# Finding the 256 best keys per query: counting scores against a threshold, bit by bit, instead of taking the best eight 32 times

## The chip, the cores and the metric

The kernel runs on one core of one Trainium2 chip. The metric is the time of one execution on the device, in microseconds (us), less being better. A core has a matrix engine (TensorE, PE in the profile, with its weight loads shown apart as PEld), a vector engine (VectorE, DVE), an engine for activation functions (ScalarE, ACT), a general one (GpSimd, POOL) and one that mostly issues transfers (SyncE, SP). Each runs its own instruction stream in order, and they wait for each other by semaphores.

## The reference, cut to what matters

The program chains three blocks on 1024 positions of width 1024; the change lies in the second. There a sparse attention (`dsa_attention`) scores every key for every query, keeps the best 256 keys that lie at or before the query, and attends over these alone:

```python
dots = einsum('bqhd,bsd->bqhs', qib, k_idx) * idx_scale        # 4 index heads of 64
score = einsum('bqh,bqhs->bqs', wb * w_scale, relu(dots))
score = where(causal, score, -inf)
_, sel = lax.top_k(score, 256)                                 # equal scores: the lower key first
logits = einsum('bqhd,bqkhd->bqhk', qb, gather(k, sel)) * attn_scale
p = softmax(where(valid, logits, NEG));  out = einsum('bqhk,bqkhd->bqhd', p, gather(v, sel))
```

Beside it the block has a second attention (`diff_attention`: the difference of two softmaxes over all earlier keys, four heads), a gated unit, and 24 column groups of gates (3072 columns of `w_in`). Queries go in 8 tiles of 128. In tiles 0 and 1 there are at most 256 keys, so nothing needs to be selected; tile i from 2 to 7 has (i + 1) * 128 keys, 384 to 1024.

## The kernel before, in words

Block 2's mixing stage is `mix2`. Each engine's stream is written by Python generators, one `yield` to a step, and `both(a, b, ratio)` merges two of them: one step of `a`, then `ratio` steps of `b`, and the same on every engine, so that the engines' streams match. The outermost merge (R1 = 2.3) puts the index work ahead: after each index step come 2.3 steps of the rest. The rest is a second merge (R2 = 2.0): after each step of the attentions come two steps "beside", the projections of the gated unit and of the sparse attention and then the gates, whose matmuls TensorE has in plenty.

- Index work (`pe_index2`, `act_index2`, `dve_index2`): for tile i and up to 512 keys at a time, four heads' scores are multiplied (PE), put through Relu into one of two buffers (ACT, L2293) and added up with a weight each (DVE, L2077 and L2079). One step holds all four heads. A causal mask is added (L2088). Then the selection, in 32 steps for a tile: `max` finds the eight best of the row (L2092), `match_replace` overwrites them in a work copy (L2094). After 32 rounds the 256 best are overwritten, and the keys where score and work copy are equal are those not selected (`notsel`, L2098).
- Difference attention (`dve_diff2` and its partners): 8 tiles of 4 heads, numbered D0 to D31 here. PE multiplies two sets of scores; DVE masks each, takes the negated maximum (L2110, L2112) and scales it (L2114); ACT takes the exponential with that as bias (L2310); DVE combines the two (L2127, L2129, L2131); PE turns the result (L368), ACT copies it, PE multiplies by the values.
- Sparse attention (`dve_attend2` and its partners): heads A0 to A31, after D31. From tile 2 on DVE first adds NEG where `notsel` is 1 (L2209), then takes the maximum (L2212). Its scores are emitted two heads ahead, and `selected` holds it back until the tile's selection is emitted; steps beside go on meanwhile.
- POOL splits the weights of every chunk into high and low parts behind ACT (L514, L522).

In this order the last selection step of tile 7 falls after A24. The scores are in one buffer and the selections of the tiles follow one another; DVE's stream is in order, so a pair of selection instructions stands ahead of whatever attention instruction comes next.

Of the kernel before, what the change touches and what calls it, by code (L numbers as in the profile page):

```python
# [9 lines left out]
ALU = mybir.AluOpType  # L10
# [3 lines left out]
I32 = mybir.dt.int32  # L14
# [1696 lines left out]
OFF = [sum(range(1, i + 1)) * 128 for i in range(9)]  # L1711
# [42 lines left out]
def mix2(p, s, c2):  # L1754
# [4 lines left out]
    s.notsel = p.sb(c2, [128, 36 * 128], BF16)  # L1759
    s.rb = [p.sb(c2, [128, 512]) for _ in range(2)]  # L1760
    s.score, s.work = [p.sb(c2, [128, S]) for _ in range(2)]
# [8 lines left out]
    s.m8, s.rms4, s.mx, s.lam = sm[:, 32:40], sm[:, 40:44], sm[:, 44:52], sm[:, 64:66]  # L1770
# [7 lines left out]
    s.kn = s.work[:, :].rearrange("p (t c) -> p t c", c=128)  # L1778
# [94 lines left out]
R1, R2 = 2.3, 2.0  # L1873
# [14 lines left out]
def index_chunks():  # L1888

    return [(i, k0, min(512, (i + 1) * 128 - k0)) for i in range(2, NT) for k0 in range(0, (i + 1) * 128, 512)]  # L1890
# [128 lines left out]
def dve_mix2(p, s, V, Vd, Vf):  # L2019
# [27 lines left out]
    for t in range(NT):  # L2047
        v.tensor_scalar(s.kn[:, t, 0:64], s.kn[:, t, 0:64], s.kmv[:, t, 0:1], s.score[:, t:t + 1],
# [3 lines left out]
    for name, dst in (("cq", s.cqT), ("ck", s.ckT)):  # L2052
        for c in range(2):
            u = s.U[name, c, 0]
            V.wait_ge(*u.full)
            v.tensor_copy(half(dst, c, 0), u.x[:, :]).then_inc(*V.free(u))
# [9 lines left out]

def dve_index2(p, s, V, flags):
# [3 lines left out]
    for i, k0, m in index_chunks():  # L2071
        for h in range(4):
            r, sc, wt = s.rb[n % 2][:, 0:m], s.score[:, k0:k0 + m], s.iw[:, i, h:h + 1]
# [7 lines left out]
            n += 1  # L2081
        yield
        nk = (i + 1) * 128
        if k0 + m < nk:
            continue
        dg = s.score[:, nk - 128:nk]
        V.own()
        v.tensor_tensor(dg, dg, p.tri[:, :], ALU.add).then_inc(*V.step())  # L2088
# [2107 lines left out]
```

## Time and profile before

| what | value |
|---|---|
| time, median of 3 runs | 4049.48 us (4046.31 to 4059.98) |
| the profiled execution's own time | 4041.11 us |
| its span, first to last instruction | 4039.4 us |
| PE busy over the span | 3664.8 us (91%) |
| DVE busy over the span | 1760.8 us (44%) |
| granted TensorE clock, mean | 0.951 of full speed |

The profile is of one execution. A view by stretches gives, for each stretch of the span, how long each engine was busy and the mean clock granted to TensorE (1.00 is 2.4 GHz, 0.50 is 1.2 GHz). A matmul at the lower clock is busy longer, so busy time of PE in a stretch whose clock is below 1.00 holds some lost time too. The view of waits gives an engine's idle time by what ended it. Where a group of instructions has several shapes, its mean mixes them, unless the shapes are kept apart. The names `t` are buffers in SBUF, `pg`, `pss` and `po` are banks of PSUM.

### The profile page before, as it was taken

To read this page: it belongs to the slowest core of one execution; us is meant where nothing else is said; L and a number is where in the kernel's file an instruction comes from. 1 tells how busy PE (TensorE), PEld (TensorE's weight loads), DVE (VectorE), ACT (ScalarE), POOL (GpSimd) and SP (SyncE) were. 2 spreads that over 40 slices of the span, in tenths; PEclk is the share of its full clock that TensorE was granted. 3 is DMA by queue.
4 is the path that set the end of the run, shared out by engine and by line. 5 is a ranking of instruction groups with operands and counts; after the bars stand their busy time and mean duration, and the time that the engine had idled before them with its cause. 6 is when DMAs were issued, how large, how long until landed. Compare 5 with 4: busy or idle time off the path is not lost. (4 is left out here: it accounts for less than half of the span.)

```text
span 4039.4 us, 48769 instructions
## 1 busy us (share of the span) xinstructions
PE 3664.8 (91%) x20616; PEld 2955.0 (73%) x20616; DVE 1760.8 (44%) x3004; ACT 1070.1 (26%) x1983; POOL 644.9 (16%) x527
## 2 busy tenths in 40 slices
PE   6998988878988888898899999999889998899999
PEld 3486555558876656566788889998877886697779
DVE  1003445844077878872433333334644435213422
ACT  3002223233142332223322121113333232141331
POOL 0000000002121101102311111113321112221441
PEclk9999998988898989999999999999999999999999
DMA  6111000022110111112511111111111111111242
GB/s 225 31 32 62 11 21 1 1 94 67 37 32 22 35 40 52 45 44 89 182 53 53 42 53 42 43 53 53 50 39 53 43 47 43 41 50 53 92 147 96
DMA packets 224730, 229.08 MB, mean 57 GB/s; under 512 B 11633, under 2 KB 181761, under 8 KB 224385
## 3 DMA queue, kind: packets, MB, share of 16 engines
q1 hardware_dynamic: 210688, 200.79, 16.0%
q10 hardware_dynamic: 13824, 25.17, 1.6%
q8 instruction: 163, 2.67, 0.3%
q14 instruction: 55, 0.44, 0.0%
HBM read 188.18 MB, written 37.75 MB: 56 GB/s over the span
## 5 line engine op out<-in xcount | busy, mean ns | idle before, releaser
L356 PE MATMUL pg<-t,t 128*128 128x256 f32 (+3 forms) x8024 | 1531.6, 345 | 70.5 <-ACT t L765 19.1
L356 PEld LDWEIGHTS pg<-t,t 128*128 128x128 f32 (+1 forms) x8024 | 1237.2, 197 | 265.7 <-issue 77.6
L356 PE MATMUL pg<-t 128*128 128x256 f32 (+7 forms) x5642 | 1221.6, 371 | 82.9 <-POOL t L2711 18.9
L356 PEld LDWEIGHTS pg<-t 128*128 128x128 f32 (+3 forms) x5642 | 870.6, 194 | 295.4 <-issue 162.5
L522 POOL TENSOR_TENSOR t<-t,t 128x1024 fp32r<-128x1024 f32 (+2 forms) x129 | 303.6, 2362 | 1188.4 <-ACT t L514 1188.3
L356 PEld LDWEIGHTS po<-t 128*128 128x128 f32 (+3 forms) x2734 | 372.4, 192 | 70.0 <-issue 30.8
L356 PE MATMUL po<-t 128*128 128x64 f32 (+5 forms) x2734 | 401.1, 296 | 8.9 <-DVE t L1298 8.9
L368 PE MATMUL pg<-t 128*128 128x128 f32 x1196 | 197.4, 299 | 176.8 <-DVE t L2131 33.0
L368 PEld LDWEIGHTS pg<-t 128*128 128x128 f32 x1196 | 152.0, 153 | 264.4 <-issue 109.3
L356 PE MATMUL po<-t,t 128*128 128x512 f32 (+2 forms) x1448 | 293.0, 352 | 0.9 <-ACT t L765 0.9
L356 PEld LDWEIGHTS po<-t,t 128*128 128x128 f32 (+1 forms) x1448 | 229.1, 190 | 42.6 <-issue 7.6
L687 POOL TENSOR_SCALAR t<-t 128x1 f32<-128x1 f32 (+3 forms) x107 | 38.0, 355 | 1349.3 <-ACT t L656 877.2
L356 PE MATMUL pss<-t 64*128 64x256 f32 (+10 forms) x1248 | 219.0, 417 | 22.7 <-DMA t<-in_w_ada_dram 21.6
L356 PEld LDWEIGHTS pss<-t 64*128 64x128 f32 (+4 forms) x1248 | 107.9, 173 | 130.0 <-issue 111.6
L2711 POOL TENSOR_TENSOR t<-t 128x512 fp32r<-128x512 f32 x64 | 82.8, 1293 | 620.6 <-ACT t L2693 620.6
L2092 DVE MAX8 t<-t 128x8 f32<-128x384 f32 (+5 forms) x192 | 170.7, 889 | 3.1
L2094 DVE MATCH_REPLACE8 t<-t 128x384 f32<-128x384 f32 (+5 forms) x192 | 168.2, 876 | 0.0
L514 ACT ACTIVATE t<-t 128x1024 fp32r<-128x1024 f32 (+2 forms) x129 | 132.4, 1041 | 112.4 <-DMA t<-in_w_out_dram 42.7
L2661 DVE TENSOR_TENSOR t<-t,pg 128x256 f32<-128x256 f32 x192 | 80.2, 420 | 149.4 <-PE pg L356 149.4
L2649 DVE TENSOR_TENSOR t<-t 128x512 f32<-128x512 f32 x64 | 44.3, 692 | 229.5 <-ACT t L2689 229.5
L2679 ACT ACTIVATE t<-t 128x1024 fp32r<-128x1024 f32 x64 | 66.3, 1051 | 218.8 <-PE po L356 218.1
L2639 DVE TENSOR_TENSOR t<-t 128x1024 fp32r<-128x1024 f32 x64 | 85.7, 1343 | 54.0 <-ACT t L2679 54.0
(364 smaller groups left out, 2521.7 us busy)
## 6 DMA issues: line engine op xcount, KB each, us to landing
t<-in_w_in_dram SPq DMA_DIRECT2D x100, 512.0 KB, 4.0
t<-in_w_ff_dram SPq DMA_DIRECT2D x32, 1024.0 KB, 5.4
gates_between<-t ACTq DMA_DIRECT2D x96, 256.0 KB, 2.0
t<-gates_between SPq DMA_DIRECT2D x96, 256.0 KB, 2.7
t<-in_w_in_dram SPq DMA_DIRECT2D x15, 1024.0 KB, 5.3
t<-in_w_ada_dram SPq DMA_DIRECT2D x12, 1024.0 KB, 5.5
t<-in_x_dram SPq DMA_DIRECT2D x16, 512.0 KB, 9.4
t<-in_w_out_dram SPq DMA_DIRECT2D x8, 1024.0 KB, 9.0
```

The lines of the kernel that those rows point to most:

```text
L356: ins = T.e.matmul(out, a, b, start=start and i == 0, stop=stop and i == n - 1, skip_group_check=True)
L368: ins = T.e.transpose(u.x[:, n * 128:n * 128 + 128], b, p.ident[:, :])
L514: A.e.activation(p.high[:, i, 0:n], p.raw[:, i, 0:n], ACT.Copy).then_inc(*A.give(p.s_whigh))
L522: G.e.tensor_tensor(p.low[:, i, 0:n], p.raw[:, i, 0:n], p.high[:, i, 0:n].bitcast(F32), ALU.subtract).then_inc(*G.give(p.s_wlow))
L687: G.e.tensor_scalar(out, sums, 1.0 / n, eps, ALU.mult, ALU.add).then_inc(*G.step())
L2092: v.max(s.m8, src[:, 0:nk]).then_inc(*V.step())
L2094: v.match_replace(s.work[:, 0:nk], s.m8, src[:, 0:nk], -3.0e38).then_inc(*V.step())
L2639: v.tensor_tensor(lo, w.w[:, :, (i % 2) * n:(i % 2) * n + n], hi.bitcast(F32), ALU.subtract).then_inc(*V.give(s.s_split))
L2649: v.tensor_tensor(b, b, b, ALU.mult).then_inc(*V.step())
L2661: v.tensor_tensor(xs, xs, u.x[:, 0:256], ALU.add).then_inc(*V.free(u))
L2679: a.activation(mlp_part(s, i)[0], w.w[:, :, (i % 2) * n:(i % 2) * n + n], ACT.Copy).then_inc(*A.give(s.s_high))
L2711: G.e.tensor_tensor(half(s.al, c, h), s.tmp[n % 2], half(s.ah, c, h).bitcast(F32), ALU.subtract).then_inc(*G.give(s.s_act))
```

## The change

The 256th best score of a row is found as a number, by fixing its bits from the highest down, and the keys are compared with it.

- The selection goes in two batches, tiles 2, 3, 4 and tiles 5, 6, 7. Each tile has its own score buffer; `notsel` of a tile takes the place of the scores of the tile before. All index products of a batch come first, one head to a step (4 times as many steps as before for them).
- `dve_threshold`: counts the scores that are at least 0 (sign of the threshold), multiplies the scores by that sign so that the bits of the threshold's magnitude can be found, and then goes through bits 30 to 0. For each bit and each of the three tiles one `tensor_scalar` compares the whole row with the trial value and adds up the results (`accum_out`); each count is a step. After the third tile, three instructions of 128x3 decide the bit for all three tiles at once.
- `dve_picked`: multiplies the sign back, counts the scores above the threshold, and lets only so many scores equal to it pass, in order of keys, by a running sum (`tensor_tensor_scan`).
- POOL sets 43 constants of one column each near the stage's start, ahead of the weight splits.
- R1 is 1.75 instead of 2.3, with 248 index steps instead of 208.
- Beside it: the factor 32 ** -0.5 of the difference attention goes into the copy of its queries, so that its 64 scalings of a maximum (L2114) are gone; the buffer `kn` lies in another place.

```diff
-R1, R2 = 2.3, 2.0
+R1, R2 = 1.75, 2.0
+TOP = 256
+BATCHES = ((2, 3, 4), (5, 6, 7))
@@ the steps in which the other engines rest beside a selection
+def picking(batch, flags):
+    yield from rest(2 + 31 * len(batch))
+    for i in batch:
+        yield from rest(2)
+        flags.add(("index", i))
+        yield
+def index_units(batch):
+    return [(i, k0, min(512, (i + 1) * 128 - k0), h) for i in batch for k0 in range(0, (i + 1) * 128, 512)
+            for h in range(4)]
@@ def pe_index2 (act_index2 and dve_index2 alike)
-    for i, k0, m in index_chunks():
-        for h in range(4):
+    for batch in BATCHES:
+        for i, k0, m, h in index_units(batch):
...
-        yield
-        if k0 + m == (i + 1) * 128:
-            yield from rest(32)
-            flags.add(("index", i))
             yield
+        yield from picking(batch, flags)
@@ def dve_index2
-        src = s.score
-        for r in range(32):
-            V.own()
-            v.max(s.m8, src[:, 0:nk]).then_inc(*V.step())
-            V.own()
-            v.match_replace(s.work[:, 0:nk], s.m8, src[:, 0:nk], -3.0e38).then_inc(*V.step())
-            src = s.work
-            yield
-        V.own()
-        v.tensor_tensor(s.notsel[:, OFF[i]:OFF[i] + nk], s.score[:, 0:nk], s.work[:, 0:nk],
-                        ALU.is_equal).then_inc(*V.step())
+            if h == 3 and k0 + m == (i + 1) * 128:
...
+                v.tensor_tensor(dg, dg, p.tri[:, :], ALU.add).then_inc(*V.step())
+            yield
+        yield from dve_threshold(s, V, x)
+        yield from dve_picked(s, V, x, flags)
+def dve_count(s, V, x, i, than, op):
+    q = s.q
+    k = len(q.written)
+    if k >= 2:
+        V.wait_ge(*q.written[k - 2])
+    V.e.tensor_scalar(q.unread[x][k % 2][:, 0:(i + 1) * 128], s.sc[i][:, :], than, 0.0, op, ALU.add,
+                      accum_out=q.count[:, i - 2:i - 1]).then_inc(*V.step())
+    q.written.append(V.prev)
@@ def dve_threshold, after the sign
+    for b in range(30, -1, -1):
+        V.own()
+        for i in batch:
+            dve_count(s, V, x, i, q.trial[:, i - 2:i - 1], ALU.is_ge)
+            if i < batch[-1]:
+                yield
+        V.own()
+        v.tensor_tensor(q.taken[:, g], q.count[:, g], q.least[:, g], ALU.is_ge).then_inc(*V.step())
+        V.own()
+        v.copy_predicated(q.P[:, g], q.taken[:, g], q.trial[:, g]).then_inc(*V.step())
+        V.own()
+        if b:
+            dve_trial(q, V, g, b - 1)
...
+        yield
+def dve_trial(q, V, g, b):
+    V.e.tensor_tensor(q.trial[:, g].bitcast(I32), q.P[:, g].bitcast(I32),
+                      q.bits[:, b:b + 1].broadcast_to([128, 3]), ALU.bitwise_or).then_inc(*V.step())
@@ def dve_picked, for each tile of the batch
+        v.tensor_scalar(sc, sc, q.sign[:, c:c + 1], None, ALU.mult).then_inc(*V.step())
+        dve_count(s, V, x, i, T, ALU.is_gt)
+        v.tensor_scalar(tie, sc, T, None, ALU.is_equal).then_inc(*V.step())
+        yield
+        v.tensor_scalar(need, q.count[:, c:c + 1], -1.0, float(TOP), ALU.mult, ALU.add).then_inc(*V.step())
+        v.tensor_tensor_scan(rank, tie, tie, 0.0, ALU.add, ALU.max).then_inc(*V.step())
+        yield
+        v.scalar_tensor_tensor(tie, rank, need, tie, ALU.is_gt, ALU.mult).then_inc(*V.step())
+        v.scalar_tensor_tensor(s.notsel[i][:, :], sc, T, tie, ALU.is_lt, ALU.add).then_inc(*V.step())
@@ def dve_diff_scores
-        V.own()
-        v.tensor_scalar(m, m, 32.0 ** -0.5, None, ALU.mult).then_inc(*V.step())
@@ def pool_mix2
+    pool_select_consts(s, G)
```

DVE's stream between D29 and D30 before. L2127, L2129 and L2131 are the combination of D29, L2110 to L2114 the maxima of D30, L2092 and L2094 a round of tile 5's selection (768 keys):

```order
L2127 RECIPROCAL t<-t 128x1
L2129 TENSOR_SCALAR t<-t 128x1
L2131 SCALAR_TENSOR_TENSOR t<-t 128x1024
L2092 MAX t<-t 128x8
L2094 MATCH_REPLACE t<-t 128x768
L2092 MAX t<-t 128x8
L2094 MATCH_REPLACE t<-t 128x768
L2110 TENSOR_TENSOR pss<-pss,t 128x128
L2112 TENSOR_REDUCE t<-pss 128x1
L2114 TENSOR_SCALAR t<-t 128x1
L2110 TENSOR_TENSOR pss<-pss,t 128x128
L2112 TENSOR_REDUCE t<-pss 128x1
```

The same place in the changed kernel, where L2237, L2239 and L2241 are the combination of D29, L2222 and L2224 the maxima of D30, L2141 a count and L2174, L2176 and L2186 the decision on a bit:

```order
L2141 TENSOR_SCALAR t_5360,t<-t 128x768
L2237 RECIPROCAL t<-t 128x1
L2239 TENSOR_SCALAR t<-t 128x1
L2241 SCALAR_TENSOR_TENSOR t<-t 128x1024
L2141 TENSOR_SCALAR t_5361,t<-t 128x896
L2141 TENSOR_SCALAR t_5360,t<-t 128x1024
L2174 TENSOR_TENSOR t<-t 128x3
L2176 COPY_PREDICATED t<-t 128x3
L2186 TENSOR_TENSOR t<-t 128x3
L2222 TENSOR_TENSOR pss<-pss,t 128x128
L2224 TENSOR_REDUCE t<-pss 128x1
L2222 TENSOR_TENSOR pss<-pss,t 128x128
```

Where two rounds (four passes over the row) stood between a combination and the next maxima, there are now two counts (two passes) and, after every third count, three small instructions.

TensorE's stream at the index products of tile 3 before. `x4` is the four heads in a row; the rows around are a projection's matmuls:

```order
L356 MATMUL pg<-t_3936,t_4842 128x512
L356 MATMUL pg<-t_3935,t_4841 128x512
L356 MATMUL pg<-t 128x512 x4
L356 MATMUL pg<-t_3935,t_4842 128x512
L356 MATMUL pg<-t_3936,t_4842 128x512
```

And DVE's stream at tile 5's index scores in the changed kernel, where L2121 and L2123 are one head each of the index scores:

```order
L2121 TENSOR_SCALAR t<-t 128x512
L2123 SCALAR_TENSOR_TENSOR t<-t 128x512
L2222 TENSOR_TENSOR pss<-pss,t 128x128
L2224 TENSOR_REDUCE t<-pss 128x1
L2222 TENSOR_TENSOR pss<-pss,t 128x128
L2224 TENSOR_REDUCE t<-pss 128x1
L2123 SCALAR_TENSOR_TENSOR t<-t 128x512 x2
```

The four heads of an index product stood in one step with nothing between them; now the attention's instructions and the steps beside stand between them, and all tiles of a batch follow one another.

## Rows read from the trace of the kernel before

**Rows 1.** The page: the span, and each engine's busy time, share and instructions.
```profile
span 4039.4 us, 48769 instructions
PE 3664.8 (91%) x20616; PEld 2955.0 (73%) x20616; DVE 1760.8 (44%) x3004; ACT 1070.1 (26%) x1983; POOL 644.9 (16%) x527
```

**Rows 2.** Busy time by stretches from D0 to the last attention head.
```profile
core 0: us, PE busy (x) PEld busy (x) DVE busy (x) ACT busy (x) POOL busy (x), PEclk, DMA share, GB/s
1130.00:1242.50 112.50, 85.45 (x540) 75.03 (x538) 85.50 (x239) 48.21 (x94) 24.03 (x32) 0.82 0.07 19
1242.50:1323.60 81.10, 73.18 (x395) 56.19 (x396) 75.08 (x184) 27.32 (x58) 14.44 (x9) 1.00 0.10 27
1323.60:1566.70 243.10, 205.42 (x999) 149.89 (x998) 202.79 (x370) 77.86 (x149) 26.38 (x18) 0.92 0.14 41
1566.70:1712.50 145.80, 127.72 (x540) 87.94 (x539) 128.70 (x189) 42.76 (x90) 17.10 (x8) 0.95 0.17 51
1712.50:1793.80 81.30, 72.85 (x337) 53.78 (x336) 74.32 (x90) 22.37 (x44) 8.78 (x4) 0.94 0.15 43
1793.80:1861.00 67.20, 63.74 (x340) 48.52 (x340) 14.20 (x15) 21.53 (x37) 7.17 (x3) 1.00 0.14 44
```

**Rows 3.** The same stretches, `max` (L2092) alone: length, DVE busy, count, clock.
```profile
1130.00:1242.50 112.50, 17.62 (x32) 0.82 0.07 19
1242.50:1323.60 81.10, 22.07 (x32) 1.00 0.10 27
1323.60:1566.70 243.10, 55.02 (x62) 0.92 0.14 41
1566.70:1712.50 145.80, 47.83 (x43) 0.95 0.17 51
1712.50:1793.80 81.30, 28.14 (x23) 0.94 0.15 43
```

**Rows 4.** The same, `match_replace` (L2094) alone, each with its load of eight values.
```profile
1130.00:1242.50 112.50, 19.87 (x64) 0.82 0.07 19
1242.50:1323.60 81.10, 24.14 (x64) 1.00 0.10 27
1323.60:1566.70 243.10, 59.02 (x124) 0.92 0.14 41
1566.70:1712.50 145.80, 50.56 (x86) 0.95 0.17 51
1712.50:1793.80 81.30, 29.60 (x46) 0.94 0.15 43
```

**Rows 5.** Waits of PE, 1130 to 1861 us: total, times, longest.
```profile
PE pg L368 <- DVE t L2131: 33.0, 19, 3.3
PE pg L356 <- ACT t L765: 19.4, 16, 4.2
```

**Rows 6.** DVE's instructions by shape: count, busy us, mean ns, idle before.
```profile
L2092 DVE MAX8 t<-t 128x8 f32<-128x1024 f32 x32 | 39.2, 1224 | 0.7
L2079 DVE SCALAR_TENSOR_TENSOR t<-t 128x512 f32<-128x512 f32 x18 | 13.5, 752 | 3.8 <-ACT t L2293 2.5
L2114 DVE TENSOR_SCALAR t<-t 128x1 f32<-128x1 f32 x64 | 9.8, 153 | 2.2
L636 DVE TENSOR_SCALAR t<-t 128x1024 f32<-128x1024 f32 x10 | 7.5, 753 | 53.8 <-POOL t L689 53.8
L3910 DVE TENSOR_TENSOR_SCAN t<-t 128x1024 f32<-128x1024 f32 x2 | 4.5, 2280 | 0.0
```

**Rows 7.** ACT's read of its accumulator, 1130 to 1861 us, by shape.
```profile
L2310 ACT ACTIVATION_READ_ACCUMULATOR t<-pss,t 128x1 f32 x64 | 12.3, 193 | 0.0
```

**Rows 8.** The timeline around a weight split of POOL: start, duration, engine.
```profile
1181.90 0.27 DVE L2129 TENSOR_SCALAR t<-t 128x1 f32<-128x1 f32 x1
1181.95 4.87 POOL L522 TENSOR_TENSOR t<-t,t 128x1024 fp32r<-128x1024 f32 x2 [1.73 <-ACT t L514]
1182.21 2.37 DVE L2131 SCALAR_TENSOR_TENSOR t<-t 128x256 f32<-128x256 f32 x1
```

More of the change, by code:

```diff
@@ L1758, in mix2 @@
     s.kiT = p.sb(c2, [128, S])
-    s.notsel = p.sb(c2, [128, 36 * 128], BF16)
     s.rb = [p.sb(c2, [128, 512]) for _ in range(2)]
-    s.score, s.work = [p.sb(c2, [128, S]) for _ in range(2)]
+    select_buffers(p, s, c2)
     s.P1 = [p.sb(c2, [128, S]) for _ in range(2)]
@@ L2064, in dve_mix2, with select_buffers, pool_select_consts @@
     run(both(dve_index2(p, s, V, flags), both(attention, beside, R2), R1))
+def select_buffers(p, s, c2):
+    q = s.q = Stage()
+    s.sc = {i: p.sb(c2, [128, (i + 1) * 128]) for i in range(2, NT)}
+    s.notsel = {i: p.rounded(s.sc[i - 1], [128, (i + 1) * 128], 0, BF16) for i in range(3, NT)}
+    s.notsel[2] = p.sb(c2, [128, 3 * 128], BF16)
+    q.unread = [[p.rounded(s.sc[7], [128, S], skip, BF16) for skip in (0, 2048)],
+                [p.rounded(b, [128, S], 0, BF16) for b in s.rb]]
+    q.ties = [(s.sc[6][:, :], s.sc[5][:, :]), (s.kiT[:, :], s.iqT[:, 0, :])]
+    q.written = []
+    small = p.sb(c2, [128, 60])
+    q.least, q.span, q.count, q.sign, q.T, q.need = [small[:, a:a + 6] for a in range(0, 36, 6)]
+    q.P, q.trial = small[:, 36:42], small[:, 42:48]
+    ints = p.sb(c2, [128, 48], I32)
+    q.taken, q.bits = ints[:, 0:6], ints[:, 16:48]
+    q.s_consts = p.sig("selection_bits")
+def pool_select_consts(s, G):
+    q = s.q
+    for b in range(31):
+        G.e.memset(q.bits[:, b:b + 1], 1 << b).then_inc(*G.step())
+    for i in range(2, NT):
+        G.e.memset(q.least[:, i - 2:i - 1], float((i + 1) * 128 - TOP + 1)).then_inc(*G.step())
+        G.e.memset(q.span[:, i - 2:i - 1], float(2 * TOP - 1 - (i + 1) * 128)).then_inc(
+            *(G.step() if i < NT - 1 else G.give(q.s_consts)))
 def dve_index2(p, s, V, flags):
@@ L2070, in dve_index2 @@
     n = 0
-    for i, k0, m in index_chunks():
-        for h in range(4):
-            r, sc, wt = s.rb[n % 2][:, 0:m], s.score[:, k0:k0 + m], s.iw[:, i, h:h + 1]
+    for x, batch in enumerate(BATCHES):
+        for i, k0, m, h in index_units(batch):
+            sc, r, wt = s.sc[i][:, k0:k0 + m], s.rb[n % 2][:, 0:m], s.iw[:, i, h:h + 1]
             V.wait_ge(*s.U["index", i, k0, h].free)
@@ L2286, in act_index2 @@
     n = 0
-    for i, k0, m in index_chunks():
-        for h in range(4):
+    for batch in BATCHES:
+        for i, k0, m, h in index_units(batch):
             u = s.U["index", i, k0, h]
@@ L2294, in act_index2 @@
             n += 1
-        yield
-        if k0 + m == (i + 1) * 128:
-            yield from rest(32)
-            flags.add(("index", i))
             yield
+        yield from picking(batch, flags)
 def act_diff_scores(p, s, A, n):
@@ L2409, in pool_mix2 @@
     G.wait_ge(*s.K["kmv"])
-    pool_root(p, G, s.score[:, 0:8], s.kmv[:, :, 1], 1.0, 1e-6).then_inc(*G.give(s.s_kroot))
+    pool_root(p, G, s.kroot, s.kmv[:, :, 1], 1.0, 1e-6).then_inc(*G.give(s.s_kroot))
     for half_chunk in range(14):
@@ L2415, in index @@
     def index():
-        for i, k0, m in index_chunks():
-            yield
-            if k0 + m == (i + 1) * 128:
-                yield from rest(32)
-                flags.add(("index", i))
-                yield
+        for batch in BATCHES:
+            yield from rest(len(index_units(batch)))
+            yield from picking(batch, flags)
     def attend():
```

62 lines of the change are left out of this document (47 added, 15 removed).

## The prediction

> **What bounds the kernel now.** I read the page's sums first, then busy time by stretches, then the selection's own instructions in the same stretches, then PE's waits, then single shapes and one piece of the timeline.
>
> Over the whole span PE is busy 91% and DVE 44% [rows 1], which would make a cheaper selection worth nothing. The stretches say otherwise. From 1130 to 1793.8 us, where all selections lie, DVE is busy 566.4 of 663.8 us, 85%, and PE 564.6 us. The reader is to see that DVE fills 0.93, 0.83, 0.88 and 0.91 of the second to the fifth stretch, and that in the last row, without any selection, DVE falls to 14.2 of 67.2 us and PE rises to 63.7 (0.95) at a clock of 1.00 [rows 2]. So the selection's load slows PE. (The stretches are cut at the combinations of D8 and D16 and at the maxima that the starts of A0, A16 and A24 go with.) Of DVE's time in these stretches 170.7 us are `max` and 183.2 us `match_replace` [rows 3, 4]. PE's longest named wait is for the combination L2131, 33.0 us in 19 waits, against 19.4 us for ACT's gate copies [rows 5]: PE waits for attention work that stands in DVE's stream behind selection instructions.
>
> PE's busy time holds time lost to the lower clock. A stretch with mean clock c has lost about (1 - c) of its length, as the lower level is half the upper one. That leaves PE with 73.2 us in the second stretch, 205.4 - 19.4 = 186.0 in the third, 127.7 - 7.3 = 120.4 in the fourth, 72.9 - 4.9 = 68.0 in the fifth [rows 2].
>
> **A rule for a stretch's length.** The best-filled stretch with selection is the second: DVE 75.1 of 81.1 us, 0.93 [rows 2]. I take a stretch to last as long as its fuller engine's work divided by 0.93. By that rule the four stretches would last now 80.7, 218.1, 138.4 and 79.9 us, 517.1 in all, all of them by DVE; they last 551.3. The excess of 34.2 us lies mostly (25.0) in the third stretch, where the index products of tiles 4 and 5 stand in one step of four. The first stretch I leave out of the rule: at a clock of 0.82 it is held by other chains.
>
> **What the change removes from DVE.** By stretch, the selection passes: 37.5, 46.2, 114.0, 98.4 and 57.7 us [rows 3, 4]. The 64 scalings, 9.8 us, nearly all in the first three stretches, 2.6, 2.5 and 4.6 us [rows 6]. The six comparisons of score and work copy are one pass each, 5.3 us by `max`'s rate, of which I put 0.6, 0.7, 0.8, 2.0 and 1.2 us in the stretches.
>
> **What it adds.** Where each count comes in the attention's progress is in the instruction order: 31, 43, 59, 63 and 2 counts in the five stretches, 198 in all; the first 99 are of batch one, so the 59 are 25 of batch one and 34 of batch two. 62 decisions on a bit: 9, 14, 18, 21 and none.
> - A count is one pass over 512 keys on average in batch one, 896 in batch two. No row shows a DVE instruction that adds up its results. From below it is the plain `tensor_scalar` L636, 753 ns at 1024; from above the scan L3910, 2280 ns; `max`, which also reads one row and keeps a running result, takes 1224 ns at 1024 [rows 6]. I take the last: 0.69 and 1.09 us. For the read of the sum the nearest row is ACT's, 193 ns, part of which overlaps [rows 7]; I take 0.10, with 0 and 0.19 as ends. So 0.79 and 1.19 us.
> - A decision is three instructions of three columns, each waiting for the one before. L2114 lasts 153 ns [rows 6], and L2131 starts 0.31 us after L2129 [rows 8]. Ends 0.15 and 0.31 each, 0.45 to 0.93 a decision; I take 0.65.
> - The two openings (sign, and one multiplication of each row at L636's rate): 2.6 us in the first, 3.3 in the third stretch.
> - The ends, per tile two more plain passes, a scan and two `scalar_tensor_tensor` (752 ns at 512 [rows 6]), without the count: 12.5 us for batch one, in the third stretch; for batch two 1.3 us in the fourth and 17.4 in the fifth.
> - Index scores are as many as before, 40 instructions of about 0.7 us, but earlier: +7.5, 0, +4.3, -12.0 and 0 us.
>
> **The sum on DVE.** First stretch 85.5 - 37.5 - 2.6 - 0.6 + 7.5 + 24.5 + 5.9 + 2.6 = 85.3 us. Second 75.1 - 49.4 + 34.0 + 9.1 = 68.8. Third 202.8 - 119.4 + 4.3 + 19.8 + 40.5 + 11.7 + 12.5 + 3.3 = 175.5. Fourth 128.7 - 100.4 - 12.0 + 75.0 + 13.7 + 1.3 = 106.3. Fifth 74.3 - 58.9 + 2.4 + 17.4 = 35.2. Together 471 instead of 566 us.
>
> **The sum in time.** The first stretch stays. In the others PE is now the fuller engine: 73.2, 186.0, 120.4 and 68.0 us, by the rule 78.7, 200.0, 129.5 and 73.1, together 481.3 us. If the excess of 34.2 us stays whole, the gain is 517.1 - 481.3 = 36 us; if it goes whole, 551.3 - 481.3 = 70 us. For its going speaks that index products now come one head to a step and that a waiting attention instruction stands behind one count instead of a pair of passes, 1.2 instead of 2.5 us at 1024; against it that 24 index steps in a row tie PE, ACT and DVE to each other while DVE's selection rests. I take the middle, 53 us. The last stretch has no selection in either kernel. POOL's 43 constants stand ahead of a split whose weights PE needs only later: nothing. The queries' factor rides in a copy that is there anyway: nothing. PE's matmuls are the same ones.
>
> The profiled execution took 4041.1 us, 1.7 over its span and 8.4 below the median of the runs, as single runs spread; 4041.1 - 53 = 3988 for such an execution, and the median 4049.5 - 53 = 3996.
>
> **A lock between DVE and POOL.** L2131 on 256 columns took 2.37 us where it began beside a weight split of POOL, and ended with the split [rows 8]. A decision has instructions with two inputs as well. There are 31 splits in the stretches of about 2.4 us, and a decision every 9 us: a third of the splits, some 10, would hold a decision for about 1.2 us, 13 us of DVE's time; at worst all 31 whole, 74 us. By the rule the first costs nothing while PE is the fuller engine.
> The Trainium skill (SBUF — State Buffer, Who interferes with whom) says that a DVE instruction with two SBUF inputs, or one in a two-port mode, contends with GpSimd, and that a `tensor_scalar` which writes out its accumulator enters no such mode. By that rule the counts are neither held nor faster than one element a cycle, which speaks against the second rival below; the trace agrees on the two-input case with its 2.37 us, and no row shows the accumulating one.
>
> **The rivals.**
> - *The excess goes and the counts are cheap* (L636's rate: 0.58 and 0.78 us). DVE has 62 us less still, but PE bounds already: 70 us by the rule, 80 if PE fills to the last stretch's 0.95. 3975. For it: the same opcode is that fast without a sum. Against: the sum.
> - *Latency stays the bound.* PE's named waits are short, at most 3.3 us each [rows 5], and a combination still passes DVE, PE and ACT in turn; the index steps bring new waits. Then a third of the 53 us comes, and 18 us leave 4031. For it: PE has waits for ACT too; against: the last stretch has the same chain in its sparse form and fills PE to 0.95.
> - *The count streams like the scan* (slower). It adds as it goes, and a dependent sum takes two cycles an element in L3910. Then a count costs 1.22 us in batch one and 2.01 in batch two, +0.43 and +0.82. The stretches gain 13, 19, 39, 52 and 2 us of DVE: the first lasts 14 us longer, the others 94, 230, 170 and 73 us, 567 + 14 = 581 against 551; with half the excess, 17 us, that is 47 us slower, 4096. It turns slower than before at about half that surcharge, when a count at 1024 takes some 1.8 us. Against it: `max` keeps eight running results at one cycle an element.
> - *No change within measurement*: the gain of the counts is eaten by dear decisions (0.93 us) and by held ones. With 0.19 us a read, 0.93 a decision and 13 us held, DVE has 48 us more, and the gain with the excess kept falls to 13 us; with three times the holding it is nothing.
>
> **How the numbers follow.** Forecast 3996: 0.56. The cheap rival 0.14, latency 0.17, the slow scan 0.07, nothing 0.06. The likeliest's own range is 13 to 80 us of gain, 3969 to 4036; with the rivals' bounds I give 3965 to 4040. A measurement of this kernel tells 0.3%, 12 us, from no change. Faster 0.87, same 0.05, slower 0.08.
>
> **What would show it.** A count at 1024 of 1.2 to 1.4 us; below 0.9 is the cheap rival, above 1.8 the slow one. DVE busy some 95 us less over the mixing stage. From D8 to D16 about 79 us, from D16 to A0 about 200 to 215, and from there to the last head 10 to 20 us less than now. The wait for the combination below 25 us. The clock at 0.95 or more from D16 on. If DVE is lighter by that much and the stage is no shorter, the rule of the fuller engine is wrong, and latency held it.

## The result, and the profile after

The changed kernel took 4034.21 us, the median of 8 runs (4023.0 to 4046.82), beside 4049.68 us for the kernel before in the same session; the ratio is 0.9958, 95% interval 0.9944 to 0.9973. A second session gave 4036.75 us (10 runs) and 0.9970 (0.9958 to 0.9981). So the change is faster by 12 to 17 us, where 53 were forecast: the sign was right, the time lies inside the range that was given, and the size was missed by a factor of three to four.

From the page of the changed kernel, to be laid beside [rows 1]:

```profile
span 4045.0 us, 48804 instructions
PE 3692.3 (91%) x20616; PEld 2962.9 (73%) x20616; DVE 1653.9 (41%) x2994; ACT 1069.5 (26%) x1983; POOL 646.5 (16%) x570
```

DVE works 107 us less than before, PE's 20616 matmuls are busy 27 us longer, and the span is 6 us longer: this profiled execution (4046.82 us) happens to be the slowest of its eight. So stretches are compared here, not spans. In the traces of this study what follows the last attention head's maximum takes 2195 to 2210 us: 2195.6 in the trace of before, 2204.2 in this one.

DVE's new instructions by shape (count, busy us, mean ns, idle before), in the stage:

```profile
L2141 DVE TENSOR_SCALAR_CACHE_REDUCE t<-t 128x1024 bf16<-128x1024 f32 x33 | 42.0, 1271 | 0.0
L2141 DVE TENSOR_SCALAR_CACHE_REDUCE t<-t 128x512 bf16<-128x512 f32 x33 | 24.4, 739 | 0.0
L2141 DVE DVE_READ_ACCUMULATOR t<-t 128x1 f32 x198 | 16.4, 83 | 0.0
L2174 DVE TENSOR_TENSOR t<-t 128x3 int32<-128x3 f32 x62 | 22.6, 364 | 2.2
L2176 DVE COPY_PREDICATED t<-t 128x3 f32<-128x3 int32 x62 | 12.5, 201 | 2.1
```

A count costs about what `max` cost [rows 6]: 1.27 us at 1024 keys beside 1.22, and its read 0.08 us.

The stretches, cut at the same combinations and maxima as [rows 2] (D8, D16, A0, A16, A24):

```profile
core 0: us, PE busy (x) PEld busy (x) DVE busy (x) ACT busy (x) POOL busy (x), PEclk, DMA share, GB/s
1130.00:1257.00 127.00, 96.97 (x559) 79.90 (x559) 80.37 (x234) 51.74 (x101) 24.50 (x32) 0.82 0.08 21
1257.00:1339.90 82.90, 75.69 (x398) 57.53 (x396) 70.42 (x197) 27.16 (x58) 14.29 (x9) 0.98 0.10 26
1339.90:1593.10 253.20, 227.57 (x1017) 152.34 (x1016) 169.57 (x362) 82.83 (x157) 27.14 (x17) 0.90 0.13 38
1593.10:1714.40 121.30, 114.34 (x511) 83.09 (x510) 106.65 (x233) 35.48 (x75) 17.18 (x8) 0.99 0.22 63
1714.40:1790.70 76.30, 70.36 (x338) 52.22 (x337) 33.63 (x38) 22.26 (x44) 8.98 (x4) 0.98 0.16 46
```

DVE is lighter in every stretch, nearly as forecast (461 us over the five instead of 471). But only the fourth and the fifth became shorter, by 24.5 and 5.0 us. The first, forecast as unchanged, is 14.5 us longer, the second 1.8, and the third, forecast 30 to 40 us shorter, 10.1 longer. Part of the third is a matter of this execution. The same trace there, in four pieces:

```profile
1400.00:1410.00 10.00, 8.65 (x46) 6.35 (x43) 8.83 (x16) 3.16 (x7) 0.00 (x0) 0.98 0.30 79
1410.00:1440.00 30.00, 29.31 (x66) 15.78 (x65) 6.88 (x12) 7.96 (x16) 2.36 (x1) 0.50 0.03 9
1440.00:1450.00 10.00, 10.00 (x34) 5.75 (x34) 3.95 (x7) 2.85 (x6) 0.00 (x0) 0.64 0.29 78
1450.00:1462.70 12.70, 12.01 (x37) 5.65 (x37) 6.00 (x12) 4.45 (x8) 4.10 (x3) 1.00 0.05 21
```

For 30 us the granted clock is 0.50, the lower of the two levels, where the second batch's index products stand (ahead of it PE was busy 8.65 of 10 us). A second trace of the same kernel, from another execution, has there, and in its first three stretches:

```profile
1409.80:1449.70 39.90, 37.40 (x142) 20.75 (x143) 18.18 (x34) 16.18 (x31) 6.47 (x4) 0.96 0.11 33
1128.00:1257.40 129.40, 100.69 (x555) 83.06 (x554) 79.47 (x234) 51.73 (x100) 24.47 (x32) 0.79 0.07 19
1257.40:1340.60 83.20, 75.98 (x392) 57.72 (x391) 70.41 (x197) 27.19 (x58) 14.30 (x9) 0.97 0.10 26
1340.60:1581.60 241.00, 215.36 (x1022) 146.67 (x1022) 169.57 (x362) 82.92 (x157) 27.15 (x17) 0.95 0.14 40
```

From D22 to D24 it takes 39.9 us instead of 55.1, so 15 us of the first trace there were the clock's and no property of the kernel, and over the whole third stretch the two differ by 12. The longer first stretch is there again, and so is the second at 83 us. The five stretches together last 661 us in the first trace and 651 in the second, where the kernel before has 664: with 106 us less work on DVE the stage is hardly shorter. The changed kernel's index products stand in the first and the third stretch only. The waits of the changed kernel, 1130 to 1861 us (us in total, times, longest), to be laid beside [rows 5], and two of the kernel before:

```profile
ACT t L2404 <- PE pg L356: 64.9, 34, 6.8
DVE t L2123 <- ACT t L2404: 61.7, 26, 6.7
DVE t L2121 <- ACT t L2404: 17.5, 7, 6.5
PE pg L368 <- DVE t L2241: 23.6, 18, 5.3
```
```profile
ACT t L2293 <- PE pg L356: 24.8, 17, 6.4
DVE t L2077 <- ACT t L2293: 27.3, 9, 6.2
```

PE's wait for the combination (L2241, before L2131) fell from 33.0 to 23.6 us, as forecast. But ACT's Relu copies of the index products now wait 64.9 us for PE (24.8 before), and DVE's accumulations 79 us for those copies (30 before). A piece of the timeline in the first batch's index steps (start, duration, engine; only instructions of the index chain and what stands before them on ACT):

```profile
1151.63 1.12 PE L356 MATMUL pg<-t 64*128 64x512 f32 x2
1152.79 0.60 ACT L2404 ACTIVATE t<-pg 128x512 f32<-128x512 f32 x1 [1.97 <-PE pg L356]
1153.40 1.28 ACT L2418 ACT_TABLE_LOAD   x1
1153.42 0.49 DVE L2121 TENSOR_SCALAR t<-t 128x512 f32<-128x512 f32 x1 [1.65 <-ACT t L2404]
1154.01 1.12 PE L356 MATMUL pg<-t 64*128 64x512 f32 x2
1155.39 0.59 ACT L2404 ACTIVATE t<-pg 128x512 f32<-128x512 f32 x1
1156.02 0.75 DVE L2123 SCALAR_TENSOR_TENSOR t<-t 128x512 f32<-128x512 f32 x1 [1.05 <-ACT t L2404]
```

A product of one head (its two passes) takes PE 1.12 us. ACT idles 1.97 us before the copy, DVE 1.65 us before its 0.49 us of work; then ACT goes on with the attention's Exp in between. The three engines go in lockstep here, and the selection's part of DVE, which was to be the relieved one, rests. The loads of ACT's tables are no more than before, 16 of 1.28 us in the stage of either kernel. Waits of engines that are not full need not cost time; whether these do is asked below.

### The profile page after: what moved, and what is told of

The parts are those of the page before. It is cut to its first block and busy times, and to the rows that moved or that the text cites. A ratio compares the mean times of both kernels' runs of the same rounds, so it can differ in the third digit from the quotient of the medians.

```text
span 4045.0 us, 48804 instructions
## 1 busy us (share of the span) xinstructions
PE 3692.3 (91%) x20616; PEld 2962.9 (73%) x20616; DVE 1653.9 (41%) x2994; ACT 1069.5 (26%) x1983; POOL 646.5 (16%) x570
## 5 line engine op out<-in xcount | busy, mean ns | idle before, releaser
L356 PE MATMUL pg<-t 128*128 128x256 f32 (+6 forms) x5642 | 1243.1, 372 | 84.2 <-POOL t L2817 18.8
L368 PE MATMUL pg<-t 128*128 128x128 f32 x1196 | 197.4, 299 | 156.4 <-DVE t L2241 23.6
L368 PEld LDWEIGHTS pg<-t 128*128 128x128 f32 x1196 | 152.0, 153 | 244.3 <-issue 102.3
L687 POOL TENSOR_SCALAR t<-t 128x1 f32<-128x1 f32 (+3 forms) x107 | 37.3, 348 | 1383.0 <-ACT t L656 877.5
L2141 DVE TENSOR_SCALAR_CACHE_REDUCE t<-t 128x384 bf16<-128x384 f32 (+5 forms) x198 | 181.0, 940 | 1.7
L765 ACT ACTIVATE t<-pg 128x512 f32<-128x512 f32 x82 | 48.9, 596 | 198.1 <-PE pg L356 197.9
```

Of the source, the lines that this page charges most:

```text
L356: ins = T.e.matmul(out, a, b, start=start and i == 0, stop=stop and i == n - 1, skip_group_check=True)
L368: ins = T.e.transpose(u.x[:, n * 128:n * 128 + 128], b, p.ident[:, :])
L687: G.e.tensor_scalar(out, sums, 1.0 / n, eps, ALU.mult, ALU.add).then_inc(*G.step())
L765: A.e.activation(B.outs[i % n], u.x[:, :], ACT.Copy).then_inc(*A.free(u))
L2141: V.e.tensor_scalar(q.unread[x][k % 2][:, 0:(i + 1) * 128], s.sc[i][:, :], than, 0.0, op, ALU.add, accum_out=q.count[:, i - 2:i - 1]).then ...
```

## The experiments

All times are medians beside the kernel before on the same chip (4047 to 4050 us). A ratio's interval is some 0.0015 to each side, 6 us, and up to 0.0025 where only four runs were counted. "Attention steps per selection step" is R1.

**How many heads to an index step.** In the changed kernel, on PE, DVE and ACT alike: two heads, two heads in the order 0, 2, 1, 3, and four heads. The other engines' index steps are halved or quartered to match.

```diff
@@ two heads
-            yield
+            if h % 2:
+                yield
@@ two heads, the order 0, 2, 1, 3
-            for h in range(4)]
+            for h in (0, 2, 1, 3)]
...
-            yield
+            if h in (2, 3):
+                yield
@@ four heads
-            yield
+            if h == 3:
+                yield
```

> The changed kernel with the index products two heads to a step instead of one (heads 0 and 1, then 2 and 3; the two lie on different halves of the matrix engine's rows). Theory P (lost pairing): in the trace before, two index products in a row on different row halves took 1.13 us at 512 keys (x4 rows of 64x512), in the changed kernel one alone takes 1.12 us; 40 lone products cost about 36 us instead of 18, and with them 24 lock-step steps. P expects 18 us of matrix work back plus some waits: 20 to 35 us faster than the changed kernel, ratio to the kernel before 0.987 to 0.991. Rival L (latency: the gain of a lighter vector engine is lost anywhere, not at the index products): within 8 us of the changed kernel, ratio 0.994 to 0.998.

> As e1, two heads to a step, but in the order 0, 2, 1, 3, so that the two of a step lie on the same half of the rows; the sum over heads is formed in that order too. Theory P says that what e1 gains comes from the pairing: e2 gives back 15 us or more of it and lies 5 to 15 us below the changed kernel. If the number of steps (each a handover from PE to ACT to DVE) is what costs, e2 equals e1 within 6 us.

> The changed kernel with all four heads of an index product in one step, as before the change; R1 stays 1.75, so that the selection ends some 30 of the other steps earlier. P expects the same pairing as e1 and fewer handovers but longer bursts: within 8 us of e1. If handovers one by one are the main cost, it is faster than e1 by 8 us or more; if bursts cost (PE waits for a free bank behind ACT's Relu), slower than e1.

Measured: two heads 4021.84 us, ratio 0.9944 (0.9925 to 0.9962); two heads in the order 0, 2, 1, 3 4033.77, 0.9966 (0.9952 to 0.9981); four heads 4032.53, 0.9967 (0.9952 to 0.9983). The first two differ only in the order of the heads, and so in which half of the 128 rows neighbouring products lie. Pairs brought 12 us where I had expected 20 to 35. Steps half as many, but without pairs, brought nothing clear (0.4 and 3 us against the changed kernel's two medians), so the number of steps by itself costs next to nothing. Four heads, expected within 8 us of two, came out 11 slower. By form in the stage, the 512-column products of the changed kernel, then of the kernel with two heads to a step:

```profile
L356 PE MATMUL pg<-t 64*128 64x512 f32 x48 | 30.8, 726 | 1.5 <-ACT t L2452 1.5
```
```profile
L356 PE MATMUL pg<-t 64*128 64x512 f32 x44 | 14.3, 686 | 3.4 <-ACT t L2455 2.7 <-ACT t L765 0.7
```

The kernel before has 19.7 us in such a row, and the same-half order 29.2. From the timeline of the kernel with two heads, two products (two passes each):

```profile
1136.35 1.13 PE L356 MATMUL pg<-t 64*128 64x512 f32 x4
```

Two products in opposite halves run beside each other and end after 1.13 us together, where one alone takes 1.12 (the timeline above). One head to a step loses this pairing: by the first two kernels, 12 us. The Trainium skill (TensorE: Matmul & The Clock Gate, Why this matters for your kernels) says that matmuls of fewer than 128 rows run concurrently when each lies in its own row group; 1.13 us for two beside 1.12 for one agrees with it, at 64 rows.

The lockstep waits fell in both kernels as well. From four heads, then from two:

```profile
ACT t L2406 <- PE pg L356: 18.5, 13, 4.3
```
```profile
ACT t L2406 <- PE pg L356: 17.4, 11, 2.9
```

They had been 64.9 us in the changed kernel. So 46 us less of this wait brought the four-headed kernel 2 us: ACT's wait is a mark of the chain and not what it costs. Why four heads gained nothing was still open.

**What the counts and the products cost in the changed kernel.** First the counts of the 31 bits and their decisions left out, then the products with their copies and accumulations (scores filled with one), then both:

```diff
-        for i in batch:
-            dve_count(s, V, x, i, q.trial[:, i - 2:i - 1], ALU.is_ge)
-            if i < batch[-1]:
-                yield
...
+        for i in batch[:-1]:
+            yield
```
```diff
-            mm(T, u.x[:, 0:m], [(s.iqT[hp:hp + 64, h // 2, i * 128:i * 128 + 128], s.kiT[hp:hp + 64, k0:k0 + m])]
...
-            A.e.activation(s.rb[n % 2][:, 0:m], u.x[:, 0:m], ACT.Relu).then_inc(*A.free(u))
...
-                v.tensor_scalar(sc, r, wt, None, ALU.mult).then_inc(*V.step())
-            else:
-                v.scalar_tensor_tensor(sc, r, wt, sc, ALU.mult, ALU.add).then_inc(*V.step())
+                v.memset(sc, 1.0).then_inc(*V.step())
```

> The changed kernel with the counts of the 31 bits and the decisions on them left out (the threshold stays 0), all steps and everything else in place: how much the stage still depends on the selection's load. Vector engine lighter by about 250 us. If the matrix engine bounds the stage once the counts cost what they do (my rule of the fuller engine), 0 to 15 us faster than the changed kernel; if the vector engine's load or its head-of-line waits still hold PE, 30 us or more.

> The changed kernel without the index products, their Relu copies and their accumulation (each tile's scores are set to one by a fill; the counting runs on as before, on equal scores); the steps stay where they are. Theory 'index chain': the 40 products in single steps, with their copies and accumulations, cost the attention what the change did not bring; they are worth 30 us of PE and 27 of DVE in the stage, so 3990 to 4005, with D0 to D4 back at about 40 us and D22 to D24 at about 30. Rival 'attention chain': the stage is held by the attention's own round through PE, ACT and DVE; then leaving the products out gives back only a part of PE's 31 us for their own length, 4015 to 4030, and D0 to D4 stays near 60.

> Both left out: the index products with their copies and accumulations, and the counts with their decisions (the mask comes from fixed numbers); what is left of the selection is its closing. It is the length of the stage with nearly no selection. Theory 'index chain': the two costs lie in different stretches (the products at D0 to D4 and D22 to D26, the counts elsewhere) and add up, so 40 us below the kernel without counts (3995), 3950 to 3965. Rival 'attention chain': without either the stage is about what it is without counts, 3975 to 3990.

Measured: without counts 3994.94 us (0.9881, 0.9857 to 0.9905), without products 3973.5 (0.9814, 0.9799 to 0.9828), without both 3932.75 (0.9717, 0.9703 to 0.9732). The counts cost about 39 us, the products about 61, both together 101: they add up, and the 40 products are the dearer part. Without them D0 to D4 takes 37.3 us (62.0 and 66.3 in the two traces with them) and D22 to D24 23.4. The theory of the index chain had said 3990 to 4005 without products and 3950 to 3965 without both. The two kernels came out some 17 us below these ranges and far from the rival's, so the theory had the direction and priced the products too low.

Without the counts, what had been expected by the rule of the fuller engine was 0 to 15 us, since DVE is not the fuller one; 39 came. The stretch from D8 to D16 shows it undisturbed, as no product of the changed kernel stands there. Without the counts, and then with them and the ratio 1.6, a run told below:

```profile
1241.50:1316.80 75.30, 75.30 (x390) 58.37 (x389) 27.75 (x68) 27.29 (x58) 14.31 (x9) 0.96 0.11 29
```
```profile
1259.50:1349.90 90.40, 78.28 (x407) 59.48 (x406) 74.18 (x211) 27.17 (x59) 14.32 (x9) 0.97 0.09 24
```

The changed kernel takes 82.9 us there, with PE at 75.7 and DVE at 70.4. Without counts PE is busy the whole 75.3. So the counts held PE back by 7.6 us although PE was the fuller engine, and of the three kernels the one with more work on DVE takes longer. PE does not fill to a fixed share of 0.93.

**The same two in the kernel before.** The passes' edit is shown; a fill of the work copy, one for each tile, stands in for them. The products go as above.

```diff
-            v.max(s.m8, src[:, 0:nk]).then_inc(*V.step())
-            V.own()
-            v.match_replace(s.work[:, 0:nk], s.m8, src[:, 0:nk], -3.0e38).then_inc(*V.step())
```

> The kernel before without its index products, Relu copies and accumulations (scores filled with one; all 192 pairs of max and match_replace run on). In the changed kernel the same removal brought 63 us. Theory 'dearer products': the change made the products dearer, by breaking their pairs and their block of four, so here they are worth much less, 30 to 45 us: 4003 to 4018. Rival 'no change in their price': 55 to 65 us here too, 3983 to 3993, and what the change failed to bring lies in the counting.

> The kernel before without the 192 pairs of max and match_replace (the mask comes from a filled buffer); the steps and the index products stay. The same for the counts of the changed kernel brought 39 us. Theory 'dearer products': the passes cost what the changed kernel's counts cost plus the prediction's saving, 75 to 95 us: 3955 to 3975. Rival: the passes cost 50 to 65 us only, 3985 to 4000, and the saving was over-estimated by the rule of the fuller engine.

Measured: without products 4007.89 us (0.9899, 0.9874 to 0.9924), without passes 3965.3 (0.9791, 0.9769 to 0.9812). The products cost 39 us, the passes 82, both as the theory had it. So the change cut the passes' price from 82 to about 39 us, 43 less, and raised the products' from 39 to about 61, 22 more. Each of the four prices is a difference of two medians and uncertain by 6 to 10 us. The rest, some 7 us, is the difference of what is left (4047 - 39 - 82 = 3926, against the measured 3933), within the uncertainty of the sums.

**One head to a step, alone, in the kernel before**, and the two controls: the density alone, and the pairs alone.

```diff
-R1, R2 = 2.3, 2.0
+R1, R2 = 2.01, 2.0
```
```diff
-        yield
+            yield
```
```diff
-        for h in range(4):
+        for h in (0, 2, 1, 3):
```

> The kernel before with one alone of the change's parts: its index products one head to a step instead of four (attention steps per selection step 2.01 instead of 2.3, so that both end at the same place). Theory 'lost pairing': products of two neighbouring heads no longer run beside each other, some 12 us slower, 4060 to 4065. Rival: the order of the products is worth nothing, and a single head to a step loosens the work as the prediction supposed: 4035 to 4050. By form, 40 to 48 products of 64x512 take about 31 us in place of 19.7 under the first, 20 under the second.

> The kernel before with 2.01 attention steps per selection step in place of 2.3, nothing else. Theory 'density': the passes stand closer in the attention, DVE (0.83 to 0.93 full) holds it more, 20 to 30 us slower, 4067 to 4077; then one head to a step cost 20 to 28 of the 48 us of that kernel. Rival 'all of it was the single heads': 4045 to 4052.

> The kernel before with the four heads of an index step in the order 0, 2, 1, 3 in place of 0, 1, 2, 3: two neighbouring products then mostly lie in the same half of the 128 rows, nothing else differs. Theory 'pairs': they no longer run beside each other, only heads 2 and 1 do, 7 to 9 us more of PE: 4054 to 4060. Rival: the products' length is hidden in this stage, no change, 4045 to 4052.

Measured: one head to a step with R1 at 2.01 took 4098.18 us (1.0118, 1.01 to 1.0137), 50 us slower, not the 12 that the lost pairing alone would cost. R1 at 2.01 alone took 4085.58 (1.0075, 1.0057 to 1.0093). The order 0, 2, 1, 3 alone took 4053.45 (1.0015, 1.0001 to 1.0029). So 30 to 37 of the 50 us are density: the selection's passes stand closer in the attention (20 to 30 had been expected). 13 to 17 are the single heads, as much as the lost pairs of the changed kernel and little more. About 6, with an interval from nothing to 12, are the half of the pairs that the third kernel breaks. My first expectation had put the whole on the pairs; it missed the larger part. Density shows in PE's idle time before the transposes (L368). The stage (1130 to 1860 us) of the kernel with 2.01, then of the kernel before:

```profile
L368 PE MATMUL pg<-t 128*128 128x128 f32 x310 | 56.1, 304 | 103.4 <-DVE t L2131 43.3 <-DVE t L2157 21.6 <-DVE t L2237 19.5
```
```profile
L368 PE MATMUL pg<-t 128*128 128x128 f32 x334 | 58.8, 300 | 76.9 <-DVE t L2131 33.0 <-DVE t L2237 15.3 <-DVE t L2157 14.6
```

**The density in the changed kernel.** One number each time: 1.6 with one head to a step, 1.9 with two, 2.0 with four, against 1.75.

```diff
-R1, R2 = 1.75, 2.0
+R1, R2 = 1.6, 2.0
```

> The changed kernel with 1.6 attention steps per selection step in place of 1.75. Theory 'density': by the pairs' 22 us for 0.15, 15 to 25 us slower, 4049 to 4060. Rival: what 1.9 brought with pairs was a chance fit of steps, and 1.6 moves the time by less than 8 us, 4026 to 4042.

> The changed kernel with two heads to an index step and 1.9 attention steps per selection step in place of 1.75, so that its selection ends at the same attention step as the changed kernel's. Theory: the first pair kernel, 4021.8, gained by the pairs alone, and density matters little, since DVE is not full: 4018 to 4026. Rival: thinner counts let the attention run faster between them, as DVE's holds are what is left: 4005 to 4017.

> The changed kernel with four heads to an index step and 2.0 attention steps per selection step in place of 1.75, so that the selection ends where the changed kernel's does. Theory 'density': four heads to a step at 1.75 was 4032.5 because its counts stood too close; at 2.0 it comes to the pair kernel at 1.9 or below, 3990 to 4003. Rival: the block of four itself costs, 4010 to 4025.

Measured: 1.6 with one head 4058.98 us (1.0017, 1.0005 to 1.0028), 22 to 25 slower. 1.9 with two heads 4000.22 (0.9875, 0.9855 to 0.9896), 22 faster than two at 1.75. 2.0 with four heads 3992.76 (0.9854, 0.9836 to 0.9872), 40 faster than four at 1.75. For the second I had expected no effect; the rival was right, and the time lies 5 us below even its range. The last two and the changed kernel end their selection within two attention steps of one another (434, 433 and 436 steps: 248 x 1.75, 228 x 1.9, 218 x 2.0). The fewer of them the index products take, the more are left for the counts. The last one's stretches, with the same cuts, and its rows of the views above:

```profile
1130.00:1239.00 109.00, 86.25 (x548) 76.67 (x547) 82.95 (x249) 49.13 (x97) 24.05 (x32) 0.81 0.08 20
1239.00:1319.30 80.30, 76.59 (x405) 58.62 (x404) 63.85 (x184) 27.27 (x58) 14.27 (x9) 0.98 0.10 27
1319.30:1547.90 228.60, 201.17 (x1009) 144.66 (x1008) 176.74 (x381) 81.82 (x157) 27.00 (x17) 0.96 0.15 42
1547.90:1661.40 113.50, 111.85 (x509) 81.79 (x509) 92.40 (x209) 35.57 (x75) 16.71 (x8) 1.00 0.23 68
1661.40:1739.00 77.60, 72.15 (x340) 53.46 (x340) 34.17 (x39) 22.37 (x44) 9.51 (x4) 0.96 0.16 45
```
```profile
ACT t L2406 <- PE pg L356: 19.7, 13, 6.7
DVE t L2122 <- ACT t L2406: 15.2, 7, 6.0
PE pg L368 <- DVE t L2243: 16.2, 12, 3.9
```

DVE's work is nearly that of the changed kernel, 450 us over the five for 461; the first stretch is back below the length it had before, the third is 15 us below it, and in the fourth PE is busy 0.985 of the time. ACT's lockstep wait is at 19.7 us, where it was 64.9 in the changed kernel. But four heads at 1.75 had 18.5 already and took 40 us more. Only the ratio differs between the two four-headed kernels, so it is the density of the counts that cost these 40 us, and not the lockstep.

**Where the four-headed kernel gains.** It is 41 to 44 us faster than the changed kernel. The counts and the products left out of the four-headed kernel at 2.0, with the edits shown above:

> Four heads to an index step, 2.0 attention steps per selection step, without the index products, their Relu copies and accumulations (scores filled with one). Theory: products in a block of four cost here what they cost in the kernel before, about 40 us: 3948 to 3958. Rival: they still cost some 60, and all of the gain was in the counts: 3930 to 3940.

> The same kernel without the counts and their decisions, products kept. Theory: at 2.0 a count has more of the attention beside it, and the counts cost 15 to 25 us instead of 39: 3968 to 3978. Rival: they still cost about 40, and all of the gain was in the products: 3950 to 3958.

Measured: without products 3957.53 us (0.9782, 0.9761 to 0.9804), without counts 3969.77 (0.9808, 0.979 to 0.9825). So products cost 35 us here and counts 23. Both came as the theory had it. By medians, in us:

| kernel | selection | index products | what is left | time |
|---|---|---|---|---|
| before, four heads a step, 2.3 | 82 | 39 | 3926 (by the sum) | 4047 |
| changed, one head a step, 1.75 | 39 | 61 | 3933 (measured) | 4034 |
| four heads a step, 2.0 | 23 | 35 | 3935 (by the sum) | 3993 |

**The changed kernel again, and the queries' factor alone on the kernel before.**

```diff
-        v.tensor_scalar(m, m, 32.0 ** -0.5, None, ALU.mult).then_inc(*V.step())
...
-            v.tensor_copy(half(dst, c, 0), u.x[:, :]).then_inc(*V.free(u))
+                v.tensor_scalar(half(dst, c, 0), u.x[:, :], 32.0 ** -0.5, None, ALU.mult).then_inc(*V.free(u))
@@ ACT's half of the copy likewise; its Exp without the factor
```

> The changed kernel again, for a second trace. Theory 'index chain': D0 to D4 lasts about 62 us again and D22 to D24 about 55, with the clock at 0.50 for about 30 us from D22 on, since both come from what stands in the order there. Rival: one of the two was this one execution's; then D22 to D24 comes near 31 us and the execution ends 15 to 25 us earlier.

> The kernel before with the queries' factor of the difference attention multiplied in at the copy into SBUF, and without its 64 multiplications of the row maximum (9.8 us of DVE, in the round of each head). Theory 'round': each stands between a head's maximum and its Exp, 0.15 us twice a head and 64 in all, so up to 10 us, 4037 to 4043. Rival: it lies beside PE's work, no change, 4044 to 4050.

Measured: 4036.75 us, with D0 to D4 at 66.3 and D22 to D24 at 39.9 us: the first recurs, and the second was mostly that execution's clock, as its rival had it, though the execution ended 10 us earlier and not 15 to 25. The queries' factor alone took 4043.17 (0.9981, 0.9968 to 0.9994), a gain of about 6 us (2 to 13 by the interval): the 64 multiplications, 9.8 us of DVE [rows 6], stand in the round of each head.

## Why the prediction was right and wrong

- *The count at `max`'s rate*: right. 1271 ns and 83 ns at 1024, where 1224 and 100 were taken. The counts were neither as cheap as the plain `tensor_scalar` nor as dear as the scan, so both of those rivals are out.
- *A decision at 0.65 us*: 0.73 (364, 201 and 163 ns). The excess is the lock that was described: L2174 has a median of 164 ns and a mean of 364, with single ones up to 2.28 us, so 62 of them were held for 12.4 us in all, beside 13 estimated. By the rule of the Trainium skill (SBUF — State Buffer, Who interferes with whom), cited in the prediction, a DVE instruction with two SBUF inputs contends with GpSimd, and a `tensor_scalar` that writes out its accumulator enters none of the modes by which one with a single input does. The trace agrees: the 198 counts reach at most 1281 ns, the decision's L2174 2.28 us and its L2176 2.31. (The prediction sets the rule against "the second rival below"; the rival that it speaks against is the first, the cheap counts.)
- *DVE's sum*: right, 461 us for 471, and 107 us less over the span for 95.
- *The rule for a stretch's length, the fuller engine's work divided by 0.93*: wrong. By it the counts of the changed kernel cost nothing, as PE is the fuller engine, and taking all passes from the kernel before would bring no more than the same 36 us. Measured were 39 and 82. The prediction named the sign itself: DVE lighter by that much and the stage no shorter. DVE was lighter by 106 us, and the five stretches were shorter by 3 and 13 us in the two traces.
- *The relief of DVE in time, 36 us with the excess kept*: about right in size, by luck. Passes against counts bring 43 us, and what is left is 7 dearer. The rule priced passes and counts too low by some 40 us each, and in the difference the two errors cancel. The mechanism was another: DVE's work delays PE though neither engine is full.
- *The excess halves, 17 us of gain*: this is the step that failed, and it made the forecast too large. The prediction took the index products in single steps as a help, "for its going speaks that index products now come one head to a step". They were a cost: the products went from 39 to 61 us, 22 us the wrong way instead of 17 the right way. The argument against, in the prediction's own words, that the index steps "tie PE, ACT and DVE to each other while DVE's selection rests", had the direction. Of its waits the runs do not make the price, though. At the ratio of 1.75, single steps cost the 12 us of the lost pairs and hardly more. The rest is a term that the prediction put at nothing: 40 single steps leave only 1.75 attention steps for each selection step, where ten steps of four leave 2.0 with the same end, and that is worth 40 us. With both taken back the rest of the change brings 56 us. That this lies beside the 53 forecast is chance, as the rule behind the 53 is wrong.
- *The first stretch stays*: wrong for the same reason. Its DVE load was forecast well (85.3 us, measured 80.4), but nearly all 16 lone products of the first batch stand there; it took 127 us for 112.5, and without products 99. D0 to D4 took 39.8 us before, 62.0 and 66.3 in the changed kernel, 65.0 with two heads of the same half, 54.6 with pairs, and 44.8 with four heads at 2.0.
- *Where on PE the products lie* was left out of the sum. Their accumulations were moved from the fourth stretch to the first and third on DVE, but PE's work was not. This fits the fourth, at 121.3 us, below its 129.5, and the third above its 200; no run tests it alone.
- *PE's matmuls are the same ones*: in number yes, in time no. The 512-column products took 30.8 us for 19.7, since they lost their pairs.
- *The rival of latency*, 4031 us, lies nearest to the measured time. It had the rule's failure right, and new waits at the index steps came. But the time was not lost as it says, by the combination's round through the engines as a lower bound: PE fills to 0.985 in the fourth stretch once the counts stand less close, and from D8 to D16 wholly without them.
- *The queries' factor at nothing*: about 6 us. *The clock at 0.95 or more from D16 on*: in the third stretch 0.90 and 0.95 in the two traces.

What stays open: how the 26 us by which the products are cheaper in blocks of four at 2.0 (61 and 35) divide between pairs and density, and by which wait a denser selection delays PE; its idle time before the transposes (L368) grows with density, but no run takes that wait away alone. Selections that end later than attention step 436 weren't tried in the changed kernel; the kernel before ends its own at 478 (208 x 2.3). The version that beats both is the four-headed one at 2.0, 3992.76 us.

## What to carry to other kernels

When a change relieves an engine and at the same time splits a producer's steps finer, price the two apart. The steps by themselves cost little here; what they took from the ratio, and so from the room around every count, cost most. Do not price an engine's work at nothing because another engine is the fuller one: take the work away in one run and see. Ask of every pair of small matmuls that stood back to back whether they ran beside each other. And a ratio that spreads one stream over another wants setting again after each change of either stream; here 0.15 to 0.3 of it was worth 20 to 40 us, more than the change itself.

## What the runs showed of the hardware

- Two float32 products of 64 rows and 512 columns in opposite halves of the array end after 1.13 us together, one alone takes 1.12.
- A `tensor_scalar` with a sum over the row runs as two instructions, 1271 ns at 1024 columns from float32 to bfloat16 and 83 ns for the read. That is 1.7 times the 753 ns of the plain form from float32 to float32 [rows 6].
- Of two executions of one program, one had the granted clock at 0.50 for 30 us in a place where the other had 0.83 to 1.00, and lost 15 us by it.
